# Merge ends, pool order, eight expert slots and a shared pass of squares for two norms in a three-layer trunk

## What was changed

- Expert slots: eight instead of six (two "late" slots lie where the two buffers of weight parts begin in memory; these are not in use among the experts). Three expert units go to ring slots, two to the late slots after `ffn_hidden_ready`, two to the arena slots after `assigned`, one to the last ring slot once the router's last modulation tile is released.
- The sums of the modulation rows: part 2 of layer 0 ahead of the router, part 0 of layer 1 in its former place, parts 1 and 2 of layer 1 at the start of layer 1.
- The two norms behind the experts: one pass of squares, summed on TensorE with the weights 1 and g_final squared; both factors follow from these sums. The image's residual is multiplied by the first factor and g_final only at the end of layer 0's merge, after it is loaded again. The context's squares are summed in the last expert pair.
- Layer 1's norm: squares go straight into sums on TensorE. Of the eight residual additions of a layer, GpSimd does five and VectorE three.
- Pool order: the pool's mixing comes after the gate products of branch 1; before, it came after those of branch 0. Branch parts 1 and 2 are made behind it.
- Merge ends: the high parts of the merged activations are written as each is ready, the low parts of the first six ahead of the last gated additions. They lie in memory of their own.

```diff
-EXTRA = 2
+EXTRA = 4
...
     out += cols("w_out", (0,), "w_out", 0, KT)
-    out += mod2(0, 2)
+    out += mod2(0, 2) + mod2(1, 0)
...
-    out += mod2(1, 0) + mod2(1, 1)
...
         if l == 1:
-            out += mod2(1, 2)
+            out += mod2(1, 1) + mod2(1, 2)
...
-    expert_order = [(e0 + i) % NSLOT for i in range(NSLOT)] + [NSLOT + i for i in range(EXTRA)]
+    ring_order = [(e0 + i) % NSLOT for i in range(NSLOT)]
+    expert_order = ring_order[:3] + [NSLOT + 2, NSLOT + 3, NSLOT, NSLOT + 1] + ring_order[3:]
...
+            def add_up(ps, k, src, tiles, weight, first=True):
+                for i, t in enumerate(tiles):
+                    n = weight.shape[1]
+                    ins = mm(ps[:, i * n:(i + 1) * n], src[:, k, t * P:(t + 1) * P], weight,
+                             k == 0 and i == 0, k == KT - 1 and i == len(tiles) - 1)
+                if k == KT - 1:
+                    ins.then_inc(psum_full, 1)
             def spread(name, col, tiles):
...
-            def merge(key, chunks, ys, tags, src0=0):
+            def merge(key, chunks, ys, tags, src0=0, mixing=None):
                 for f in range(0, KT, 2):
                     for b in range(3):
                         for g in (f, f + 1):
-                            if key == 0 or (f, b) != (0, 0):
-                                project_tile(("gate", *tags, b, g), ("gate", key, b, g), chunks)
+                            project_tile(("gate", *tags, b, g), ("gate", key, b, g), chunks)
+                        if mixing and (f, b) == (0, 1):
+                            mixing()
...
+            modulation_sums(("mod2", 0), 2, cond2)
...
             hidden_turn(3)
-            modulation_sums(("mod2", 0), 2, cond2)
-            modulation_turn(("mod2", 0), 2, free=False)
+            modulation_turn(("mod2", 0), 2)
+            modulation_sums(("mod2", 1), 0, cond2)
+            modulation_turn(("mod2", 1), 0, free=False)
...
-            modulation_sums(("mod2", 1), 0, cond2)
-            statistics("final", range(2, TT))
+            ps = group("stat", ("pre", 0))
+            for k in range(KT):
+                pe.wait_ge(*E.next("norm_squares"))
+                add_up(ps, k, iSq, range(4), finalSquared[:, k, :])
+            pe.wait_ge(*E.next("rstd_ready"))
+            spread(("pre", 0), 0, range(TT))
             for l in LAYERS:
                 own = ALL if l == 0 else IMG
-                modulation_sums(("mod2", 1), 1 + l, cond2)
-                statistics(("pre", l), range(TT))
+                if l == 1:
+                    modulation_sums(("mod2", 1), 1, cond2)
+                    modulation_turn(("mod2", 1), 1)
+                    opened = []
+                    def residual_sums(k):
+                        if k == 0:
+                            opened.append(group("stat", ("pre", 1)))
+                        pe.wait_ge(*E.next("norm_squares"))
+                        add_up(opened[0], k, rSqs, range(TT), C("ones")[:, 0:1])
+                    modulation_sums(("mod2", 1), 2, cond2, each=residual_sums)
+                    pe.wait_ge(*E.next("rstd_ready"))
+                    spread(("pre", 1), 0, range(TT))
                 for t in range(2):
...
                 for g in range(4):
                     project_tile((("px", l, g), 0), ("px", l, g), own)
-                for g in range(2):
-                    project_tile(("gate", l, 0, g), ("gate", ("l", l), 0, g), own)
-                w = split(weights("pool_w", l)[:, 0:512], a=4)
-                for g in range(4):
-                    pe.wait_ge(*E.next("pooled"))
-                    ps = group("mixed", l, g)
-                    for ci, (c0, n) in enumerate(own):
-                        ins = mm(ps[:, ci * 512:ci * 512 + n], w[:, g, :], pO[:, g, c0:c0 + n], True, True)
+                def mixing():
+                    w = split(weights("pool_w", l)[:, 0:512], a=4)
+                    for g in range(4):
+                        pe.wait_ge(*E.next("pooled"))
+                        ps = group("mixed", l, g)
+                        for ci, (c0, n) in enumerate(own):
+                            ins = mm(ps[:, ci * 512:ci * 512 + n], w[:, g, :], pO[:, g, c0:c0 + n], True, True)
+                        ins.then_inc(psum_full, 1)
+                    done()
+                    pe.wait_ge(*E.next("branches_ready", 4))
+                merge(("l", l), own, [YM, YP, YG], (l,), mixing=mixing)
+                if l == 0:
+                    ps = group("rstd", "final")
+                    for t in range(4):
+                        ins = mm(ps[:, t * P:(t + 1) * P], rFinal[:, t:t + 1].to_broadcast([P, P]), C("ident"),
+                                 True, True)
                     ins.then_inc(psum_full, 1)
-                done()
-                pe.wait_ge(*E.next("branches_ready", 4))
-                merge(("l", l), own, [YM, YP, YG], (l,))
                 w_out(("l", l), lambda f: (("w_out", l), f), own)
                 statistics(("post", l), OWN_CHUNKS[l])
...
-                if key != 0:
-                    act.wait_ge(*E.next("branches_ready", 4))
-                for b in parted(key):
+                def branch_highs(b):
...
+                if key == 0:
+                    for b in parted(key):
+                        branch_highs(b)
+                else:
+                    act.wait_ge(*E.next("latent_gated"))
+                    branch_highs(0)
...
-                            if key != 0 and (f, b) == (0, 0):
-                                continue
                             high()
                             if (f, b) >= (0, 2):
...
+                        if key != 0 and (f, b) == (0, 1):
+                            act.wait_ge(*E.next("branches_ready", 4))
+                            for other in parted(key)[1:]:
+                                branch_highs(other)
...
-                act.wait_ge(*E.upto("merged_ready", base + KT))
                 v = slice(0, TOK) if chunks is ALL else slice(CTX, TOK)
                 for k in range(KT):
+                    act.wait_ge(*E.upto("merged_ready", base + k + 1))
                     act_(mHi[:, k, v], mMG[:, k, v], ACT.Copy).then_inc(*E.sig("merged_high"))
...
+            modulation_rows(("mod2", 0), 2)
...
             pair("last", None)
-            squares(R3, img, before=lambda k: act.wait_ge(*E.next("residual_ready")))
-            root("final", pick_tokens(2, 4))
-            modulation_rows(("mod2", 1), 0)
+            for k in range(KT):
+                act.wait_ge(*E.next("residual_ready"))
+                act_(iSq[:, k, :], img(R3[:, k, :]), ACT.Square).then_inc(*E.sig("norm_squares"))
...
+                if l == 1:
+                    modulation_rows(("mod2", 1), 1)
+                    for k in range(KT):
+                        act.wait_ge(*E.next("residual_updated" if k < POOL_ADDS else "residual_updated_late"))
+                        act_(rSqs[:, k, :], R3[:, k, :], ACT.Square).then_inc(*E.sig("norm_squares"))
+                    modulation_rows(("mod2", 1), 2)
+                root(("pre", l), pick_tokens(0, TT))
                 if l == 0:
-                    act.wait_ge(*E.next("ctx2_loaded", 16))
-                    squares(R3, before=lambda k: act.wait_ge(*E.next("residual_ready")))
-                else:
-                    squares(R3, before=lambda k: act.wait_ge(*E.next("residual_updated")))
-                modulation_rows(("mod2", 1), 1 + l)
-                root(("pre", l), pick_tokens(0, TT))
+                    act.wait_ge(*E.next("second_variances"))
+                    act_(rstd[:, 8:12], var[:, 2:6], ACT.Sqrt).then_inc(*E.sig("std_ready"))
...
+                v = slice(0, TOK) if chunks is ALL else slice(CTX, TOK)
+                def merged_low(k):
+                    dve.wait_ge(*E.next("merged_high"))
+                    tt_(mLo[:, k, v], mMG[:, k, v], mHi[:, k, v], ALU.subtract).then_inc(*E.sig("merged_parts"))
                 for f in range(0, KT, 2):
                     for b in range(3):
+                        if (f, b) == (KT - 2, 2):
+                            for k in range(KT - 2):
+                                merged_low(k)
+                        if mixing and (f, b) == (0, 1):
+                            mixing()
+                            for other in parted(key)[1:]:
+                                branch_lows(other)
                         for g in (f, f + 1):
...
-                v = slice(0, TOK) if chunks is ALL else slice(CTX, TOK)
-                for k in range(KT):
-                    dve.wait_ge(*E.next("merged_high"))
-                    tt_(mLo[:, k, v], mMG[:, k, v], mHi[:, k, v], ALU.subtract).then_inc(*E.sig("merged_parts"))
+                for k in range(KT - 2, KT):
+                    merged_low(k)
...
-                if q >= 2:
-                    add_square(2 * q - 3, img)
-                    add_square(2 * q - 2, img)
-            for k in range(KT - 3, KT):
```

(120 more changed lines are left out.)

89 lines of the change are left out of this document (59 added, 30 removed).

## The program it belongs to

```python
# end of the first block
x = x + mod_x[:, 5, None] * expert_choice_ffn(hx, w_router, w_exp_gate, w_exp_up, w_exp_down)
x = rms_norm(x, g_final)
# second block, for l in (0, 1)
mod = silu_c @ mod_w[l] + mod_b[l]                  # shift, scale, gate
z = split_columns_2((rmsnorm(x, pre_g) * (1 + scale) + shift) @ w_in)
y_mla, y_gla = ...                                   # latent attention, gated linear attention
y_pool = (multiscale_pool(z['pool_x']) mixed by pool_w) * pool_scale * silu(z['pool_gate'])
merged = g_mla * (y_mla @ w_bm) + g_pool * (y_pool @ w_bp) + g_gla * (y_gla @ w_bg)
x = x + gate * rmsnorm(merged @ w_out, post_g)      # the same for the context, after layer 0 only
```

## The kernel as it stood

| | before |
|---|---|
| median of 3 runs | 3140.1 us |
| the profiled execution: its own time / span | 3140.74 us / 3138.9 us |
| TensorE busy | 2852.9 us (91%) |
| VectorE / ScalarE / GpSimd busy | 982.5 / 899.4 / 640.1 us |
| mean granted clock of TensorE | 0.943 |
| the chain that ended last: TensorE / DMA / VectorE / ScalarE / GpSimd | 77% / 9% / 6% / 4% / 2% |
| HBM read / written | 405.56 / 18.09 MB |

### Profiler output for the unedited kernel

How to read it: one execution, slowest core, us unless ns; L and a number is a source line. 1 busy time by engine, 2 the same in 40 slices (tenths; PEclk the granted TensorE clock), 3 DMA queues, 4 the chain that set the end, 5 groups by cost and what they waited for, 6 DMA issues and landing times.

```text
span 3138.9 us, 37032 instructions
## 1 busy us (share of the span) xinstructions
PE 2852.9 (91%) x15178; PEld 2124.6 (68%) x15178; DVE 982.5 (31%) x1435; ACT 899.4 (29%) x1361; POOL 640.1 (20%) x324
## 2 busy tenths in 40 slices
PE   5899899999969999996999999899996989998997
PEld 3757677788753343335799667899985778576885
DVE  3321421611252112115067353211125065642113
ACT  4122333522221011104333333311124243343223
POOL 1211012044400000001221000622223231006443
PEclk6999999999969999998999899999997998999998
DMA  5143203022319999995121101111122121002222
GB/s 240 42 160 141 108 16 146 1 95 101 127 61 421 422 421 421 422 421 207 54 94 48 64 1 75 55 66 68 54 95 120 67 90 72 31 5 110 98 101 83
DMA packets 63742, 425.73 MB, mean 136 GB/s; under 512 B 6832, under 2 KB 6832, under 8 KB 16880
## 3 DMA queue, kind: packets, MB, share of 16 engines
q1 hardware_dynamic: 52416, 375.41, 30.5%
q0 software_dynamic: 2768, 28.86, 2.3%
q10 hardware_dynamic: 8416, 19.40, 1.6%
HBM read 405.56 MB, written 18.09 MB: 135 GB/s over the span
## 4 chain that ended last, share of the span: by engine, by line
PE 77%; DMA 9%; DVE 6%; ACT 4%; POOL 2%; issue 2%; SPq 0%; ACTq 0%; POOLq 0%; DVEq 0%
PE psum L647 73%; DMA ring<-in_weights 7%; PE psum L650 3%; DMA arena<-in_t_count 1%; ACT hidden_high L1497 1%; ACT hidden L1491 1%; POOL weight_parts L2626 1%; DVE arena L1919 1%; ACT arena L1506 1%; DVE small L2006 1%; DMA saved_residual<-residual 0%; POOL arena L2710 0%; ACT arena L1528 0%; DMA arena<-in_weights 0%; DVE arena L2404 0%
## 5 line engine op out<-in xcount | busy, mean ns | idle before, releaser
L647 PE MATMUL psum<-hidden_high,weight_parts 128*128 128x384 f32 (+2 forms) x3296 | 877.9, 367 | 45.4 <-DVE hidden_low L1959 19.2
L2626 POOL TENSOR_TENSOR weight_parts<-ring,weight_parts 128x1024 fp32r<-128x1024 f32 x218 | 537.9, 2469 | 1410.6 <-ACT weight_parts L1461 1391.7
L647 PEld LDWEIGHTS psum<-hidden_high,weight_parts 128*128 128x128 f32 x3296 | 614.1, 193 | 124.8 <-issue 37.6
L647 PE MATMUL psum<-arena 128*64 128x128 f32 (+8 forms) x3248 | 550.1, 377 | 18.9 <-DMA arena<-in_weights 9.1
L1461 ACT ACTIVATE weight_parts<-ring 128x1024 fp32r<-128x1024 f32 x218 | 230.3, 1059 | 1129.1 <-PE psum L647 1120.5
L647 PE MATMUL psum<-hidden_low,weight_parts 128*128 128x384 f32 (+2 forms) x1648 | 522.4, 365 | 0.0
L647 PEld LDWEIGHTS psum<-arena 128*64 128x64 f32 (+2 forms) x3248 | 302.3, 159 | 200.7 <-issue 145.8
L647 PE MATMUL psum<-arena_parts,weight_parts 128*128 128x512 f32 (+1 forms) x1728 | 372.9, 376 | 24.5 <-DVE arena_parts L2081 12.9
L647 PEld LDWEIGHTS psum<-arena_parts,weight_parts 128*128 128x128 f32 x1728 | 321.3, 193 | 71.9 <-issue 27.3
L647 PEld LDWEIGHTS psum<-hidden_low,weight_parts 128*128 128x128 f32 x1648 | 312.2, 193 | 27.6
L1506 ACT ACTIVATE arena<-psum 128x512 f32<-128x512 f32 (+4 forms) x225 | 160.0, 720 | 421.0 <-PE psum L647 403.3
(11 more groups left out here) (254 smaller groups left out, 2141.0 us busy)
## 6 DMA issues: line engine op xcount, KB each, us to landing
ring<-in_weights SPq DMA_DIRECT2D x292, 1024.0 KB, 8.0
arena<-in_weights SPq DMA_DIRECT2D x64, 1024.0 KB, 12.3
saved_residual<-residual POOLq DMA_DIRECT2D x2, 3072.0 KB, 12.3
residual<-saved_residual POOLq DMA_DIRECT2D x2, 3072.0 KB, 11.0
spilled_projections<-arena ACTq DMA_DIRECT2D x14, 384.0 KB, 2.3
arena<-spilled_projections ACTq DMA_DIRECT2D x3, 1536.0 KB, 12.4
residual<-in_acts POOLq DMA_DIRECT2D x1, 3072.0 KB, 19.2
arena<-in_bias POOLq DMA_DIRECT2D x1, 3072.0 KB, 10.7
```

What stands on the lines that cost most here:

```text
L647: return nc.tensor.matmul(o, lhsT, rhs, start=start, stop=stop)
L2626: G_.tensor_tensor(parts[:, i % 2, 1, :], tile_at(t), parts[:, i % 2, 0, :], ALU.subtract).then_inc(*E.sig("tile_split"))
```

## On the chip

Run time stayed within half a per cent, down by 0.18%.

| | before | changed |
|---|---|---|
| median, 20 runs each | 3139.77 us (3134.32 to 3147.08) | 3134.15 us (3126.78 to 3140.02) |
| ratio to before | | 0.9982 (95% interval 0.9975 to 0.999) |
| profiled execution / span | 3140.74 / 3138.9 us | 3139.51 / 3137.7 us |
| mean granted clock of TensorE | 0.943 | 0.936 |

A forecast was written before the change was run, and what follows sets the result against it. TensorE was taken as critical nearly everywhere, with DMA transfers bounding the expert stage. Gains of 8 + 19 + 8 + 11 + 7 + 3 = 56 us took 3140 to 3084 us, range 3066 to 3106.

The forecast's parts named there:

- the norm in front of layer 1: In front of layer 1: squares go straight into TensorE's sums, three of eight residual additions leave GpSimd; 8 us gained.
- the pool's order: Pool's mixing behind more gate products removes GpSimd's delays, while waits on branch parts only move; 7 us gained.
- the merge ends: 12.9 us in three waits for low parts; six of eight parts made early; 11 us gained.
- Two norms in one pass: Behind the experts: the second norm's factor is spread near 1434 instead of 1453.05; 19 us gained.
- Expert slots: Before the experts: four more units land in the transfer gap, 10 us less of a stage that transfers bound.
- The router: Ahead of the router: a modulation row there costs about 2 us back.
- The last additions: At the kernel's end: additions shared by two engines end about 3 us sooner.
- a way to the other side: In merges: loaded VectorE and ScalarE hold back gates, low parts queue behind pool sums; about 3152 us; slower 0.02.

## Afterwards

### Why the prediction was wrong

I forecast 3084 us, 56 us under before, within 3066 to 3106; the change gave 5.6 us. To tell the steps apart, the two profiles were cut into stretches that begin and end at one and the same weight tile. The stretches that the change touches became 9.6 us shorter in all (7.9 us in a second profile of the changed kernel), and the steps behind about half of my sum were right. Two steps had the wrong sign (the norm in front of layer 1 and the pool's order), and one, the merge ends, took effect at one of the three places that I counted. Of the 55 us between my sum and the profile's gain of 1.2 us, the norm in front of layer 1 makes 24.9 us, the pool's order 12.0 us, the merge ends 6.3 us, the other steps 3.2 us, and stretches with unchanged instructions 8.5 us.

**Main cause: layer 1's norm (forecast 8 us gained, measured 16.9 us lost).** I said that sending the squares straight into sums on TensorE takes away its 14.8 us wait for VectorE's additions. The wait went, but I put the cost of the sums at nothing. Six token tiles by eight feature groups are 48 products with one column each, and every one loads 128 x 128 values as weights first. A product leaves two records in the trace: 12 records take 2.72 us at a granted clock of 0.50, eight times over 21.8 us, each set behind 1.03 us of modulation products. Summing on VectorE first needs 12 records in all. With only that put back, the stretch from one spread of a norm's factor to the next fell from 42.0 to 27.8 us (28.4 before the change) and the kernel from 3134 to 3117.8 us. The trace of before already had the price, 2.72 us for one such sum of 12 records.

Beside these 2.72 us the weight loads of the 12 records are busy for 2.63 us, 219 ns each. By the Trainium skill, page "TensorE: Matmul & The Clock Gate", section "LDWEIGHTS (loading the stationary operand)", a load's time goes by the number of its columns, as columns / 1.2 in ns; an estimate from that is 107 ns for 128 columns and 10 us for the 96 records. The trace shows 21.0 us for them, so the measurement decides on the size. On the columns it agrees: eight loads of two columns beside them take 0.11 us together. What is streamed past the weights hardly matters here: with one column 12 records took 2.72 us, with 128 columns 2.93 us.

The sums are 13.5 us of the 24.9 us by which this step missed. With them taken back the stretch still lost 3.4 us instead of gaining 8 us. That part is read from the trace and tested by no run: three of the residual additions (4.19 us) had moved to VectorE, which was busy nearly without a break until the squares were added up, 23.1 us after the first spread against 25.0 us before the change; and the first projection then waited for its weights and started 9.9 us after the second spread, against 7.4 us.

**Two norms in one pass (19 us forecast).** Right: from the last combination of the experts to the first projection's last feature group it took 56.4 us before (1417.66 to 1474.09) and 36.8 us after (1416.51 to 1453.34), and the spread came 16.3 us after the combination, against 35.4 us. The same small products are here too, 64 records in 9.77 us, of which about 6 us come after the last square; no run shows what the pass would take without them.

**Expert slots (10 us, less 2 us at the router).** The 10 us were right: first product to last combination took 479.8 us before, 470.2 us with eight slots, and 480.6 us with six slots put back. The router cost 4.6 us, not 2: with a modulation row ahead of it, its weights' load was issued 2.0 us later, and the load itself took 4.8 us instead of 2.2 us, at a time when weights were being loaded at some 400 GB/s for most of it; before the change nothing else was under way there. No run takes the row back, so the cause of the longer load is not shown.

**Merge ends (11 us forecast, 4.7 measured).** I took three merges for alike. Where branch 2 is parted (the first block, layer 1), ScalarE's order puts the high part of a weight tile in front of the merged highs, and that tile's buffer is free only when TensorE ends its last branch product. So nothing was early: waits of 4.3 us stayed. With the six highs put in front, the waits fell to 2.4 us, and those two stretches by 4.3 and 3.1 us; in the first of them the granted clock went from 0.98 to 1.00. In layer 0, where branch 2 is not parted, the end gave 4.9 us, more than my 3.7 us for each merge. The Trainium skill, page "Perfetto Trace Analysis", section "Tensor Engine Instruction (MATMUL, LD_WEIGHTS)", has ScalarE take its instructions strictly in order, and the trace agrees: six copies whose inputs were long ready started at 3068.84 us, right behind the weight part that had waited 4.06 us for TensorE.

**Pool order (7 us forecast, 5.0 us lost).** I wrote that the waits on branch parts "only move behind the mixing" and still booked a gain for GpSimd's delays. The delays behind gate products did not go (waits on weight low parts 8.0 us before, 10.4 us after), and the mixing now stands in front of the one branch whose parts depend on it. With the mixing and GpSimd's order put back as they were, the wait behind it in layer 1 fell from 5.8 to 1.2 us, and the two stretches around the mixing together took 7.9 us less than before the change. What differs there from the kernel before is that branch 0's parts are made ahead of the mixing; the later place of the mixing threw this away.

**The last additions (3 us forecast).** 1.8 us.

I had named a way to the other side, VectorE and ScalarE holding back TensorE's groups. It was not the cause: TensorE's waits for ScalarE's copies out of PSUM went from 15.7 to 16.7 us, and of the low parts queueing behind the pool's sums there are the 2.4 us above. Nor was the clock the cause: its mean was 0.936 in the first profile of the changed kernel and 0.947 in the second, against 0.943 before, and both lost over 16 us in front of layer 1. With the small sums, the highs and the mixing altered together the kernel took 3098.5 us (ratio to before 0.986) at a mean clock of 0.952. Some 8.5 us of the first profile's loss lie in stretches with unchanged instructions (4.2 us before the first merge, 4.3 us in layer 0's attention, where TensorE had the lower level for 10.2 us more); the second profile had 4.2 us there. What places those half-clock stretches stays open; the 20 runs of either kernel spread over 13 us.

### What to carry to other kernels

Moving a reduction to the engine that waits for it removes the wait and adds the work to that engine: count its instructions times the row's own mean, at the clock level of that stretch, before booking the wait as gain. A wait goes only if every engine's instruction order lets the early work be early, so read the queue in front of each moved instruction, once for each variant of the loop. When a dependent step is moved later, look at what then comes right behind it.

### What the runs showed of the hardware

- A product with one column costs TensorE nearly as much as one with 128: 2.72 against 2.93 us for 12 records, both with 128 x 128 weights and at a granted clock of 0.50.
- Eight such sets with small products between them kept TensorE busy without a break from 2377.22 to 2405.23 us, and the granted clock was 0.50 all the while. From spread to spread it was busy 36.76 of 41.96 us at a mean granted clock of 0.58; with mostly waiting in that place before (10.06 of 28.44 us busy), it was 0.62.
- Waits that are 1.9 us shorter at the merge ends came with stretches 4.3 and 3.1 us shorter, and the granted clock over these rose from 0.98 to 1.00 and to 0.99.
- A 64 KB load took 4.8 us instead of 2.2 us from issue to landing when weights were being loaded beside it at some 400 GB/s for most of the time.
- The same program's profiles differ by 2.5 us up to the first merge, about 625 us in, and the runs of a kernel by 13 us, so a stage's length read between the same instructions told apart what single medians did not.
